# Gated-delta, latent-attention and PEER block on eight cores: level blocks copied by ScalarE, DRAM trips in pairs of heads, one turn of the rotary key

### What does this kernel compute?

```python
h = rms_norm(x, g1); proj = h @ w_in                # split into q, k, v, gates, latents, k_rot
# gated DeltaNet: 8 heads of 64, chunks of 64 tokens
lower = where(strict, einsum(kb, k) * decay, 0)     # 64 x 64 for each chunk and head
t_inv = solve_triangular(eye + lower, eye)
u, w = t_inv @ (v * beta), t_inv @ (kb * exp(gc))
# scan over the chunks: v_new = u - w @ state; state = state * gl + kdec^T @ v_new
# latent attention: 8 heads of 64 + 32 (rotary, shared by the heads)
mk = concatenate([k_nope, broadcast(k_rot)])
mk = rms_norm(mk, k_norm_g)                         # over the 96 elements of a head
mk = concatenate([mk[:64], rope(mk[64:], positions)])
y_b = softmax(mq @ mk^T * scale, chunk mask) @ mv @ w_mla_out
x = x + (sigmoid(g_a) * y_a + sigmoid(g_b) * y_b) @ w_o
x = x + peer_ffn(rms_norm(x, g2))                   # top-16 experts of 8 heads: rows of u_tab, v_tab
```

### What was edited?

GpSimd no longer cuts out the level parts; TensorE multiplies with the whole of `upper`, and ScalarE copies out of PSUM only the blocks that a level needs, into buffers cleared once by GpSimd: four copies of 32 partitions for the 16-level (the rows of the other block are scaled by a 0/1 column) and two for the 32-level, where one copy of 128 partitions stood. The DRAM buffers keep two heads side by side, so that their pieces are twice as long, and `lblk` and `xblk` have another order of dimensions. The rotary part of the key is weighted and turned once for the four tiles, before it is spread over the heads; its sum of squares is made there too. ScalarE makes the squares of the other 64 elements. The weights of the key's first 64 features are applied as a column, `kcol`, in ScalarE's copy of the transposed keys. The diff, cut to its core:

```diff
@@ -72,8 +72,7 @@
     near = lambda b: r // b == j // b
     m["causal64"] = j >= r
     m["neg64"] = np.where(j >= r, 0.0, NEG)
-    for b in (16, 32):
-        m[f"level{b}"] = near(2 * b) & ~near(b) & (j > r)
+    m["odd16"] = (p // 16 % 2 == 1) & (j >= 0)
     m["block16"] = np.where(near(BL) & (j > r), -1.0, 0.0)
     m["expand16"] = near(BL)
     return np.ascontiguousarray(np.concatenate([m[n].astype(np.float32) for n in MASKS + HALF_MASKS] +
@@ -306,8 +310,8 @@
         xk_loaded = each("xk_loaded", KD)
         w_loaded = each("w_loaded", NW)
         gathered = each("gathered", RING)
-        l_d = nc.dram_tensor("blocks_of_l", [H, S, BL], F32).ap()
-        x_d = nc.dram_tensor("blocks_of_inverse", [H, S, BL], F32).ap()
+        l_d = nc.dram_tensor("blocks_of_l", [HP, S, 2, BL], F32).ap()
+        x_d = nc.dram_tensor("blocks_of_inverse", [HP, S, 2, BL], F32).ap()
         def panel(name):
             n = PAN[name]
@@ -380,11 +386,12 @@
                 if n == PAN["w_uq"]:
                     sp.wait_ge(s["xblk_ready"], 1)
-                    sp.dma_start(x_d.rearrange("h (q r) i -> (h q) (r i)", r=2 * BL), xblk[:, :, :, :].rearrange("p b j i -> p (b j i)"))\
+                    sp.dma_start(x_d.rearrange("a (q r) b i -> (a q) (r b i)", r=BL), xblk[:, :, :, :].rearrange("p j b i -> p (j b i)"))\
                       .then_inc(s["lblk_stored"], 16)
                     sp.wait_ge(s["lblk_stored"], 16 * (TT + 1))
                     for t in range(TT):
-                        sp.dma_start(xrow[:, t, :, :], x_d[:, tile(t), :].rearrange("h r i -> r h i")).then_inc(s["xrow_loaded"], 16)
+                        sp.dma_start(xrow[:, t, :, :].rearrange("p (a b) i -> p a (b i)", b=2),
+                                     x_d[:, tile(t), :, :].rearrange("a r b i -> r a (b i)")).then_inc(s["xrow_loaded"], 16)
                     sp.wait_ge(s["xrow_loaded"], 16 * TT)
                 if n == PAN["w_o0"]:
@@ -659,8 +666,7 @@
                     transitions(0, 6)
                 for t in tiles:
-                    pe.wait_ge(s["off16_ready"], t + 1)
-                    chunk_products(4 + t % 2, offd[:, t], inv[:, t]).then_inc(s["y16_mm"], 1)
+                    chunk_products(4 + t % 2, upper[:, t], inv[:, t]).then_inc(s["y16_mm"], 1)
                 if p:
                     transitions(1, 0)
                     pe.wait_ge(s["trans_ready"], 2)
@@ -669,20 +675,19 @@
                     b = (6, 2)[t % 2]
                     pe.wait_ge(s["y16_taken"], t + 1)
                     pe.wait_ge(s["invT_ready"], 2 * p + 2 if t % 2 else t + 1)
-                    chunk_products(b, invT[:, t], ysb[:, t % 2])
-                    chunk_products(b + 1, ysb[:, t % 2], invT[:, t]).then_inc(s["u16_mm"], 1)
+                    chunk_products(b, invT[:, t], ysb16[:, t % 2])
+                    chunk_products(b + 1, ysb16[:, t % 2], invT[:, t]).then_inc(s["u16_mm"], 1)
                     if p:
                         scan_step(t - 1)
                 for t in tiles:
                     pe.wait_ge(s["lev16_done"], t + 1)
-                    pe.wait_ge(s["off32_ready"], t + 1)
                     chunk_products(4 + t % 2, upper[:, t], inv[:, t]).then_inc(s["y32_mm"], 1)
                 if p:
@@ -696,7 +701,7 @@
             def head_features(t):
-                pe.wait_ge(s["rope_ready"], t + 1)
+                pe.wait_ge(s["hrs_ready"], 2 * (t + 1))
                 if t == 0:
                     pe.wait_ge(s["z_taken"], TT)
                 for b in range(2):
@@ -879,7 +884,8 @@
             def store_blocks(t):
                 act.wait_ge(s["lrow_ready"], t + 1)
-                act.dma_start(l_d[:, tile(t), :].rearrange("h r i -> r h i"), lrow[:, t, :, :]).then_inc(s["lblk_stored"], 16)
+                act.dma_start(l_d[:, tile(t), :, :].rearrange("a r b i -> r a (b i)"), lrow[:, t, :, :].rearrange("p (a b) i -> p a (b i)", b=2))\
+                   .then_inc(s["lblk_stored"], 16)
             def silu(m):
                 n = S if m < KVB else P
@@ -965,14 +971,15 @@
                 store_blocks(t)
             act.wait_ge(s["lblk_stored"], 16 * TT)
-            act.dma_start(lblk[:, :, :, :].rearrange("p b j i -> p (b j i)"), l_d.rearrange("h (q r) i -> (h q) (r i)", r=2 * BL))\
+            act.dma_start(lblk[:, :, :, :].rearrange("p j b i -> p (j b i)"), l_d.rearrange("a (q r) b i -> (a q) (r b i)", r=BL))\
                .then_inc(s["lblk_loaded"], 16)
             sigmoid_gates(1)
+            act.wait_ge(s["krot_ready"], 1)
             for t, b in enumerate(latent_banks[:TT]):
                 act.wait_ge(s["mproj_mm"], t + 1)
@@ -980,6 +987,15 @@
             A(hq[:, :, :].rearrange("p a b -> p (a b)"), ps[:, b, 0:HH * QK], ACT.Copy)\
                 .then_inc(s["mproj_taken"], 1)
             heads8 = lambda b: ps[:, b, :].rearrange("p (a b) -> p a b", a=H)
+
+            def head_squares(t):
+                if t >= 2:
+                    act.wait_ge(s["hms_ready"], t - 1)
+                A(hsq[:, t % 2, :, :], hx[:, t, :, 0:NOPE], ACT.Square).then_inc(s["hsq_ready"], 1)
+
+            act.wait_ge(s["mproj_taken"], TT)
+            head_squares(0)
+            head_squares(1)
             def take_transitions(t, bank):
@@ -997,12 +1013,22 @@
                     take_transitions(0, 6)
                 for t in tiles:
                     act.wait_ge(s["y16_mm"], t + 1)
-                    A(ysb[:, t % 2, :, :], heads8(4 + t % 2), ACT.Copy).then_inc(s["y16_taken"], 1)
+                    act.wait_ge(s["ysb_cleared"], 1)
+                    for q in range(4):
+                        r, c0 = slice(q * 32, (q + 1) * 32), q % 2 * 32
+                        last = A(ysb16[r, t % 2, :, c0:c0 + BL], heads8(4 + t % 2)[r, :, c0:c0 + BL], ACT.Copy, scale=M["odd16"][r, 0:1])
+                    last.then_inc(s["y16_taken"], 1)
                 if p:
                     take_transitions(1, 0)
                 for t in tiles:
                     act.wait_ge(s["y32_mm"], t + 1)
-                    A(ysb[:, t % 2, :, :], heads8(4 + t % 2), ACT.Copy).then_inc(s["y32_taken"], 1)
+                    for c in range(2):
+                        r = slice(c * CH + 32, (c + 1) * CH)
+                        last = A(ysb32[r, t % 2, :, 0:32], heads8(4 + t % 2)[r, :, 0:32], ACT.Copy)
+                    last.then_inc(s["y32_taken"], 1)
+                if not p:
+                    head_squares(2)
+                    head_squares(3)
                 for t in tiles:
                     act.wait_ge(s["z_mm"], t + 1)
                     if p:
@@ -1016,7 +1042,8 @@
                     take_transitions(3, 1)
                     A(otok[LOW_ROWS, :], ps[LOW_ROWS, 7, :], ACT.Copy).then_inc(s["intra_taken"], 1)
                 act.wait_ge(s["hT_mm"], u + 1)
-                A(kT[:, 4 * b:4 * b + 4, tile(t)], ps[0:QK, 2 + u % 4, :].rearrange("p (a b) -> p a b", a=4), ACT.Copy).then_inc(s["hT_taken"], 1)
+                A(kT[:, 4 * b:4 * b + 4, tile(t)], ps[0:QK, 2 + u % 4, :].rearrange("p (a b) -> p a b", a=4), ACT.Copy, scale=kcol[0:QK, :])\
+                    .then_inc(s["hT_taken"], 1)
             act.wait_ge(s["hT_mm"], 2 * TT + 1)
             A(qT[:, :, :].rearrange("p (g b) c -> p g (b c)", g=2), ps[0:QK, 6:8, 0:HH * OWN], ACT.Copy).then_inc(s["hT_taken"], 1)
             for hp in range(HP):
@@ -1221,9 +1249,26 @@
                 link(tt(sq[:, :, :], upper[:, t, :, :], bc(M["block16"], H, 1), ALU.mult))
                 V.reduce_sum(lrow[:, t, :, :], sq[:, :, :].rearrange("p h (b i) -> p h i b", i=BL), AX.X).then_inc(s["lrow_ready"], 1)
+            def rotate_keys():
+                k4 = krot[:, :, :]
+                c4, s4 = cos[:, 0:TT, :], sin[:, 0:TT, :]
+                k0, k1, k2, k3 = (r[:, :, :] for r in krt)
+                raw = back[:, :, 2 * H + KVL:]
+                dve.wait_ge(s["trig_ready"], 2)
+                link(tt(k4, raw, raw, ALU.mult))
+                link(V.reduce_sum(krs[:, :], k4, AX.X))
+                link(tt(k4, raw, bc(gqk[:, 1, NOPE:], TT, 1), ALU.mult))
+                tt(k0, k4[:, :, 0:half], c4, ALU.mult)
+                tt(k1, k4[:, :, half:], s4, ALU.mult)
+                tt(k2, k4[:, :, half:], c4, ALU.mult)
+                link(tt(k3, k4[:, :, 0:half], s4, ALU.mult))
+                tt(k4[:, :, 0:half], k0, k1, ALU.subtract)
+                tt(k4[:, :, half:], k2, k3, ALU.add).then_inc(s["krot_ready"], 1)
+
             dve.wait_ge(s["beta_ready"], 1)
             derive(0)
             derive(1)
+            rotate_keys()
             dve.wait_ge(s["gsum_exp"], 2)
             tt(fl(gtmp[5][:, :, :]), gsum[:, 1, :], gsum[:, 0, :], ALU.subtract).then_inc(s["ekd_in"], 1)
@@ -1259,11 +1304,14 @@
             tt(cqT[:, :, :], ps[:, 3, 0:3 * OWN].rearrange("p (a b) -> p a b", a=3), bc(gcq[:, :], OWN, 2), ALU.mult).then_inc(s["lT_taken"], 1)
             link(V.memset(xblk[:, :, :, :], 0.0))
```

(103 more changed lines are left out.)

### Where does the old version spend its time?

The page is one execution under the profiler, slowest core; times in us unless marked ns, Lnnn a source line. Parts: engine busy times, 40 slices in busy tenths (PEclk is TensorE's granted clock), DMA queues, the critical chain, the costliest instruction groups (busy, mean ns, idle before and its releaser), DMA issues.

```text
span 498.9 us, 6556 instructions; the slowest of 8 cores (489.8 to 498.9 us)
## 1 busy us (share of the span) xinstructions
PE 319.7 (64%) x2579; PEld 168.4 (34%) x2579; DVE 273.0 (55%) x651; ACT 93.3 (19%) x174; POOL 205.7 (41%) x188
## 2 busy tenths in 40 slices
PE   3999999889489567799798811007610464008675
PEld 1445467734254267796354500001100010001110
DVE  1512796828979437666502969982758902760000
ACT  2211113523842211326411202100010000000000
POOL 0000000616196554701100267757274748886630
PEclk9999999979969978999899975557975599558999
DMA  7954020765712277006368399999999999999994
GB/s 186 324 177 172 0 104 24 233 211 230 265 32 95 37 220 296 3 5 218 139 226 321 129 372 340 318 333 333 288 301 300 309 315 340 321 316 335 325 377 147
DMA packets 35023, 112.42 MB, mean 225 GB/s; under 512 B 12848, under 2 KB 12848, under 8 KB 32176
## 3 DMA queue, kind: packets, MB, share of 16 engines
q0 software_dynamic: 18432, 67.12, 40.7%
q1 hardware_dynamic: 12256, 44.36, 26.0%
q10 hardware_dynamic: 4304, 0.52, 0.7%
HBM read 111.20 MB, written 0.79 MB: 224 GB/s over the span
## 4 chain that ended last, share of the span: by engine, by line
PE 36%; DVE 26%; DMA 16%; issue 11%; POOL 6%; another core or an unknown queue 3%; ACT 1%; SPq 1%; POOLq 0%; DVEq 0%; ACTq 0%
DMA ring<-in_v_tab,rows_u 11%; DVE ring L1467 8%; PE ps L418 6%; PE ps L429 6%; PE ps L648 4%; PE ps L446 3%; POOL ring L1582 3%; DVE tblk L1265 2%; DMA wring<-in_w_ga 2%; PE ps L767 2%; PE ps L859 2%; PE ps L472 1%; PE ps L802 1%; PE ps L489 1%
## 5 line engine op out<-in xcount | busy, mean ns | idle before, releaser
L859 PE MATMUL ps<-ring,lw 128*64 128x512 f32 x256 | 75.2, 681 | 114.3 <-DMA ring<-in_v_tab,rows_u 74.5
L1467 DVE SCALAR_TENSOR_TENSOR ring<-ring,h 128x1024 f32<-128x1024 f32 x64 | 77.1, 1250 | 30.8 <-DMA ring<-in_u_tab,rows_u 28.4
L1582 POOL DMA_INDIRECT ring<-in_u_tab,rows_u x64 | 64.8, 1012 | 41.7 <-DVE rows_u L1455 16.8
L1582 POOL DMA_INDIRECT ring<-in_v_tab,rows_u x64 | 67.0, 1047 | 36.1 <-PE ps L859 16.7
L859 PEld LDWEIGHTS ps<-ring,lw 128*64 128x64 f32 x256 | 14.6, 146 | 174.5 <-issue 110.0
L418 PE MATMUL ps<-xg,wring 128*128 128x512 f32 x64 | 30.2, 635 | 8.1 <-DVE xg L1079 8.1
L1504 POOL TENSOR_TENSOR rn<-ms,half_neg 128x8 f32<-128x8 f32 x5 | 8.2, 1656 | 56.1 <-DVE ms L1150 49.1
L429 PE MATMUL ps<-xg,wring 128*128 128x512 f32 x64 | 28.1, 595 | 0.0
L1499 DVE TENSOR_TENSOR yo<-x,ps 128x512 f32<-128x512 f32 x1 | 0.7, 686 | 45.4 <-PE ps L859 45.4
L418 PEld LDWEIGHTS ps<-xg,wring 128*128 128x128 f32 x64 | 13.0, 205 | 24.4 <-issue 16.3
L1064 ACT ACTIVATE gel<-dots 128x16 f32<-128x16 f32 x4 | 0.9, 216 | 90.3 <-DVE ring L1467 50.5
(11 more groups left out here) (336 smaller groups left out, 643.7 us busy)
## 6 DMA issues: line engine op xcount, KB each, us to landing
wring<-in_w_pq SPq DMA_DIRECT2D x3, 2048.0 KB, 10.3
wring<-in_w_ga SPq DMA_DIRECT2D x2, 2048.0 KB, 9.8
wring<-in_w_gb SPq DMA_DIRECT2D x2, 2048.0 KB, 12.5
wring<-in_w_y SPq DMA_DIRECT2D x4, 1024.0 KB, 11.1
xT<-in_x SPq DMA_DIRECT2D x8, 256.0 KB, 6.5
wring<-in_w_k SPq DMA_DIRECT2D x8, 256.0 KB, 8.3
wring<-in_w_v SPq DMA_DIRECT2D x1, 2048.0 KB, 16.3
wring<-in_w_q SPq DMA_DIRECT2D x1, 2048.0 KB, 11.0
```

Of the source, the lines that this page charges most:

```text
L859: last = pe.matmul(ps[n * OWN:(n + 1) * OWN, 2, :], lw[:, v // PK % 2, v % PK, :], ring[:, g % RING, n * 512:(n + 1) * 512], start=v == 0, ...
L1467: stt(r, r, 1.0, h2[:, :], ALU.mult, ALU.mult, accum_out=dots[:, n:n + 1]).then_inc(s["dot_done"], 1)
L1582: G.indirect_dma_start(out=ring[:, g % RING, :], out_offset=None, in_=table, in_offset=bass.IndirectOffsetOnAxis(ap=rows_u[:, n:n + 1], ax ...
```

### How fast was the old version?

| what | value |
|---|---|
| time, median of 3 runs | 500.9 us (499.84 to 513.29) |
| time of the profiled execution | 500.74 us |
| its span, slowest core | 498.9 us |
| spans of the 8 cores | 489.8 to 498.9 us |
| PE busy | 319.7 us (64%) |
| DVE (VectorE) busy | 273.0 us (55%) |
| ACT (ScalarE) busy | 93.3 us (19%) |
| POOL (GpSimd) busy | 205.7 us (41%) |
| HBM read | 111.20 MB |
| mean granted TensorE clock, slowest core | 0.852 of full speed |

### What was expected?

The prediction took the inverse stage as a serial chain that the rest, up to the last gather, waits for. 4 + 4 - 1.6, about 6.5 us off 500.9, gave 494.4 us, range 489.5 to 499.0.

### Faster or slower?

New time over old: 0.9908, so faster.

The changed kernel takes 497.85 us (median of 26 runs), the kernel before, timed beside it, 502.31 us. The ratio is 0.9908, with a 95% interval of 0.9885 to 0.9931: 4.6 us faster, between 3.5 and 5.8 us. An execution can be some per cent slower on four or all eight cores at a lower granted clock, whatever the kernel, so the ratios here are of executions without that, and the last two experiments, whose profiled executions had it on some of cores 4 to 7, are given by cores 0 to 3.

A forecast was written before the change was run, and what follows sets the result against it.

The forecast's parts named there:

- Solving gets 4.5 us shorter, and the DRAM trip 1 or 2 us: Inverse stage: without GpSimd's masks VectorE's small products shorten the chain some 4.5 us; shorter DRAM pieces may add 1 or 2.
- The expansion of the solved blocks starts near 172.4: After the DRAM trip: squares behind ScalarE's copy of the queries, then VectorE's sums, hold `expand` to 172.4; gain 4 us.
- The old waiting time: Before the change, at the end of the DRAM trip: `expand` waits until 176.37 for it.
- The small copies cost 0.8 us in each pass: Both passes: four copies of perhaps 0.3 us and two of 0.4 replace one of 0.60; costs 1.6 us together.
- Without the turns the second pass goes on 4 us earlier: Second pass: VectorE, no longer held by rotary turns until 209.90, lets scan and join go on some 4 us earlier.
- Weights and gathers shift along: Behind the inverse stage: weights and gathers should move earlier along with the gain; no size of its own.
- 4 + 4 - 1.6: Sum of gains at the expansion and in the second pass, less the small copies: about 6.5 us off 500.9.
- its own second step: At the expansion: squares behind the copy of the queries limit the gain to 4 us, whatever the DRAM trip gives beyond.

The follow-up runs named there:

- the last two experiments: Changed kernel with expansions before sums and GpSimd masks back, 505.06 us; changed kernel with old turns, squares and single-head DRAM trips, 514.91 us; kernel before 516.09 us.
- the level part alone: Changed kernel with turns and squares as before and DRAM trips by single heads: 514.91 us, beside 516.09 us for the kernel before; no ratio.

### Why was the prediction right in direction and too high in size?

The prediction was 6.5 us off, 494.4 us, in a range of 489.5 to 499.0; measured were 4.6 us off (3.5 to 5.8) and 497.85 us. The time lies in the range, near its slow end. All stretches below are means over the eight cores of one profiled execution of each kernel, unless four cores are named.

**The main cause of the gain** is that GpSimd's mask products no longer run while VectorE solves the 16 x 16 blocks. A VectorE product of 8 elements took 1.01 us beside them and takes 0.17 us without, and solving went from 18.0 to 12.7 us. Of these 5.3 us, the masks make 4.7: with mask products of the old size put back, solving took 17.5 us. The other 0.7 us is a late product that ran beside GpSimd's squares of the keys; with these put back, solving took 13.3 us.

What the masks are worth depends on what stands behind them. With the level copies alone, no masks, trips and turns as before, the stretch from the first solving product to the first choice of rows took 124.8 us against 129.4. With VectorE's expansions moved ahead of its sums of squares, putting the masks back cost 4.2 us, 3.06 of them up to the first join product (these on cores 0 to 3). In the changed kernel as it is, putting them back cost only 0.5 us up to the join and 1.7 in all, since the sums stood in the way. The steps add up so: level copies and pairs of heads together made the stretch 123.5 us against 129.6, a gain of 6.1 us, and the rotary and squares part then gave some 2.0 us of it back, to 125.5.

The SBUF — State Buffer page of the Trainium skill says, in "SBUF: two separate sides", that a VectorE operation with two SBUF inputs and a GpSimd operation that reads SBUF take one port pair in turns, the later one blocking until the earlier ends. The trace agrees in the cases read here: products with two SBUF inputs rise to 1.0 us beside GpSimd's products of 1.24 us each, sums with one input stay at 0.16 us, and a product beside GpSimd's clearing, which reads nothing, stays at 0.34 us.

Step by step:

- *Solving gets 4.5 us shorter, and the DRAM trip 1 or 2 us.* Right: without the masks 4.7 us, with another 0.7 us from the squares that was not foreseen, and 1.1 us (store and load together 7.70 us before, 6.64 after).
- *The expansion of the solved blocks starts near 172.4, since the sums of squares stand in front, and that leaves 4 us.* The mechanism was right: with the expansions put ahead of the sums the join started 3.2 us earlier. That the start came at 172.40 to the hundredth is luck, as it does so on one core alone (167.4 to 172.4 on the eight). The size was off: 1.96 us in place of 4. The old waiting time was read from the slowest core of one execution, where the load of the rows took 7.66 us; the eight cores have 4.4 to 7.7 us, 5.64 in the mean. From first product to first join product the slowest core took 28.6 us, the mean core 27.0.
- *The small copies cost 0.8 us in each pass.* Wrong in the second pass and not shown in the first. In the second, the way from TensorE's first product over the copies to the products made from them took 9.05 us with one copy a tile and with four, as TensorE's scan products fill the time; one VectorE product in place of the four copies gained nothing there. The first pass grew by 1.08 us up to ScalarE's first copy out of it (`zsb`), but by only 0.25 (22.1 to 22.3) up to the second pass's first product, and in it the four expansions took 3.8 us beside GpSimd's products in place of 2.9. One product in place of the four copies made that pass 0.8 us shorter, less than the cores differ by.
- *Without the turns the second pass goes on 4 us earlier,* 3.2 us with its copies taken off. It was 2.58. The term read the slowest core: there VectorE took TensorE's product 2.5 us after it was ready, but 0.9 us in the mean. That gives 0.8 us of the 2.58; 0.7 lies behind, where a scan product took up to 1.44 us beside GpSimd and takes 0.42 after; 0.8 lies ahead of the pass's first product, and 0.2 is one core at a lower clock. VectorE was also not held by turns and sums alone: for 4.6 us before the last sum it sat idle, waiting for GpSimd's squares of the queries. With the turns put back the pass grew by 2.2 us.
- *Weights and gathers shift along.* Up to the first choice the clock did not. From the rule's output to the first choice of rows the mean was 0.7 us shorter, though every core with a granted clock of 1.00 took 47.4 us in both kernels: it fell on six cores before and on four after.

The steps that failed are thus the size of the gain at the expansion and the size of the gain in the second pass, both read from the slowest core, and the price of the small copies: 4 + 4 - 1.6 was forecast. The table has 1.96 + 2.58 - 1.08, which is 3.46, and the 0.6 us up to 4.05 is the 0.7 us of the clock behind it, less 0.1 us at the rule's end. What the prediction named but did not draw was the consequence of its own second step: it saw that squares behind the copy of the queries would eat the DRAM gain, and didn't ask whether the part that brings them there is worth having. Undoing that part gained some 2.0 us on the changed kernel; keeping it and moving two sums behind the four expansions gained 3.1 us. Both hold up to the first choice of rows; the whole times, 498.56 and 497.15 us with intervals of a per cent either way, can't tell these kernels from the changed one.

### What carries over to other kernels?

When work moves to an idle engine, look at where it stands in that engine's order, and at what the receiver has put in front of its own next step: VectorE idled 9.67 us before a sum that nobody needed for a long time, while rows that everybody waited for lay ready for 5.3 us. When short products on VectorE take three times as long as larger ones (1.01 us for 8 elements, 0.33 for 98), look at what GpSimd does meanwhile before resizing anything. And read a wait that ends with a DMA on every core: the slowest core is picked for being unlucky, and a gain read from it alone comes out too high: here 4 and 4 us were forecast from it, and 1.96 and 2.58 came. And before a small difference between two kernels is put down to the change, compare the granted clock of the stretch: here it alone made 47.4 us into 49.1 or 50.4.

### What was not expected of the hardware?

The load of `xrow` by single heads differed between cores: in the kernel before it took 4.4 to 4.9 us on cores 0, 2, 4 and 6 and 6.0 to 7.7 us on cores 1, 3, 5 and 7. That is not a matter of odd and even. In the run of the level part alone it took 4.5, 7.8, 4.5 and 7.9 us on cores 0 to 3, but 6.7, 4.5, 4.7 and 6.1 on cores 4 to 7. In both, of each pair of neighbours (0 and 1, 2 and 3, and so on) it was quick on the core whose solving began earlier in its span, and slow on the other, which began 2.2 to 5.3 us later. With pieces twice as long it was 3.9 to 5.2 us on the eight cores of the changed kernel. So the mean gain of 1.1 us is almost all made on the later cores. Why they differ no run here shows.

A ScalarE copy of 32 partitions x 128 elements took 0.36 us in the mean (0.37 with the pause behind it), where one of 128 partitions x 512 elements takes 0.60 us: a sixteenth of the data for three fifths of the time. The Trainium skill's page ScalarE: Activation LUTs, in "What ACT_TABLE_LOAD costs", has, for 128 partitions, a fixed part of 186 ns, some 93 ns for a per-partition scale, and 0.833 ns for each element of a partition. By that page 0.39 us (with the scale) and 0.61 us (without) would be the estimate, and the trace agrees within 0.03 us, also for the copy of 32 partitions.
